# Branch and output matrices multiplied as f32, with new orders on all engines, in a hybrid decoder block

**Profile.** The page is one execution under the profiler, slowest core; times in us unless marked ns, Lnnn a source line. Parts: engine busy times, 40 slices in busy tenths (PEclk is TensorE's granted clock), DMA queues, the critical chain, the costliest instruction groups (busy, mean ns, idle before and its releaser), DMA issues.

```text
span 686.1 us, 6443 instructions; the slowest of 8 cores (680.8 to 686.1 us)
## 1 busy us (share of the span) xinstructions
PE 529.8 (77%) x2018; PEld 271.8 (40%) x2018; DVE 461.7 (67%) x1175; ACT 158.7 (23%) x367; POOL 189.6 (28%) x188
## 2 busy tenths in 40 slices
PE   0999999999898998876975775675766767648775
PEld 0455486454456438852422222222322223213322
DVE  4978866799896996549477476477386486395344
ACT  3673740200040201241112012022021021021112
POOL 0034300000573001423532432432432333324300
PEclk9999999999996999998998997997898898997898
DMA  8995407724899867999999999999999999999992
GB/s 215 283 296 189 150 1 192 238 85 162 247 296 279 315 175 268 305 332 332 341 332 340 331 331 335 333 334 335 341 335 338 333 332 342 337 336 332 329 343 116
DMA packets 34738, 191.90 MB, mean 280 GB/s; under 512 B 3984, under 2 KB 4240, under 8 KB 17424
## 3 DMA queue, kind: packets, MB, share of 16 engines
q0 software_dynamic: 18432, 134.23, 58.0%
q1 hardware_dynamic: 15696, 56.52, 26.9%
q10 hardware_dynamic: 576, 0.74, 0.5%
HBM read 190.95 MB, written 0.52 MB: 279 GB/s over the span
## 4 chain that ended last, share of the span: by engine, by line
PE 32%; DMA 30%; DVE 23%; issue 8%; POOL 3%; ACT 2%; POOLq 0%; ACTq 0%; DVEq 0%; SPq 0%
DMA rows<-in_experts,idx 26%; PE main L920 9%; PE main L881 5%; PE main L883 5%; PE main L882 5%; PE main L1105 4%; DVE junk L1566 3%; DMA more_stage<-in_weights 2%; DVE wf L1199 2%; POOL ws L648 1%; DMA pos<-in_pos 1%; DVE w L1194 1%; DVE match L1552 1%; DMA wf<-in_weights 1%; DVE match L1553 1%
## 5 line engine op out<-in xcount | busy, mean ns | idle before, releaser
L920 PE MATMUL main<-rows,diag 128*128 128x512 f32 x512 | 265.5, 680 | 115.5 <-ACT diag L700 115.5
L1566 DVE CUSTOM_DVE_ANT_0 junk<-rows,x_expert 128x1024 f32<-128x1024 f32 x128 | 154.2, 1225 | 127.5 <-DMA rows<-in_experts,idx 127.2
L920 PEld LDWEIGHTS main<-rows,diag 128*128 128x128 f32 x512 | 109.5, 219 | 270.9 <-ACT diag L700 138.9
L672 POOL DMA_INDIRECT rows<-in_experts,idx x128 | 137.8, 1077 | 252.6 <-PE main L920 204.2
L881 PE MATMUL main<-w,x_turned 128*128 128x512 bf16 (+1 forms) x192 | 68.0, 354 | 19.9 <-DVE w L1194 17.0
L1199 DVE TENSOR_TENSOR wf<-wf 128x1024 bf16<-128x1024 f32 x48 | 62.2, 1362 | 8.9 <-DMA wf<-in_weights 8.3
L882 PE MATMUL main<-w,x_turned 128*128 128x512 bf16 (+1 forms) x192 | 67.8, 353 | 0.0
L883 PE MATMUL main<-w,x_turned 128*128 128x512 bf16 (+1 forms) x192 | 67.8, 353 | 0.0
L855 ACT ACTIVATE gel<-hid 128x4 f32<-128x4 f32 (+2 forms) x37 | 7.6, 205 | 250.4 <-DVE hid L1566 250.4
L700 ACT ACTIVATE diag<-con,fac 128x128 f32<-128x128 f32 x128 | 41.4, 390 | 8.5 <-DVE fac L1157 8.2
L644 POOL TENSOR_TENSOR scan_tmp<-ws,etab 128x512 f32<-128x512 f32 x2 | 6.1, 3043 | 103.3 <-DVE ws L1397 103.3
(11 more groups left out here) (329 smaller groups left out, 615.6 us busy)
## 6 DMA issues: line engine op xcount, KB each, us to landing
wf<-in_weights SPq DMA_DIRECT2D x48, 512.0 KB, 11.2
wf<-in_weights SPq DMA_DIRECT2D x4, 2048.0 KB, 10.1
stage<-in_weights SPq DMA_DIRECT2D x20, 256.0 KB, 11.0
x_turned<-in_x_turned SPq DMA_DIRECT2D x8, 512.0 KB, 9.7
x_rows<-in_x_rows SPq DMA_DIRECT2D x8, 512.0 KB, 12.9
more_stage<-in_weights SPq DMA_DIRECT2D x12, 256.0 KB, 11.2
rows<-in_experts,idx POOLq DMA_INDIRECT x128, 22.4
mem_rows<-in_mem_rows SPq DMA_DIRECT2D x1, 1024.0 KB, 14.3
```

Source lines behind the costliest of these rows:

```text
L672: pool.indirect_dma_start(buf[n % NBUF][:, :], None, ins["experts"], bass.IndirectOffsetOnAxis(idx[:, n:n + 1], 0)).then_inc(got[n % NBUF] ...
L920: mm = pe.matmul(sum_ps[j][:, :], diag[:, n % 8, :], buf[n % NBUF][:, D + j * HALF:D + (j + 1) * HALF], start=n == 0, stop=n == SLOTS - 1)
L1566: dve.tensor_tensor_reduce(junk[:, n % 2, :], buf[n % NBUF][:, 0:D], xe[:, :], 1.0, 0.0, ALU.mult, ALU.add, hid[:, n:n + 1]).then_inc(dott ...
```

**Timings so far.**

| what | value |
|---|---|
| time, median of 3 runs | 681.84 us (681.15 to 682.14) |
| the profiled execution, its time | 687.93 us |
| the profiled execution, span of its slowest core | 686.1 us |
| spans of the 8 cores | 680.8 to 686.1 us |
| PE busy (share of span) | 529.8 us (77%) |
| DVE busy | 461.7 us (67%) |
| ACT busy | 158.7 us (23%) |
| POOL busy | 189.6 us (28%) |
| chain that ended last, by engine | PE 32%, DMA 30%, DVE 23%, issue 8%, POOL 3% |
| the gathers in that chain | 26% |
| DMA moved | 191.90 MB, of it 134.23 MB by the gathers' queue |

**Reference program.**

```
n = rms_norm(x); z = n @ w_in                      # q, k, v, g (512 each), u (256), q_m (256), gates (3 x 1024)
ret = retention(rope(q), rope(k), v); ret = ret / rms(ret) * silu(g)        # 4 heads of 128
ssm = s5(u)              # diagonal complex scan, Re(C x) + D u, gelu, GLU    256 wide
mattn = attention(q_m, mem @ w_mem_kv)                                      # 256 wide
merged = sig(g_R)*(ret @ w_branch_ret) + sig(g_S)*(ssm @ w_branch_s5) + sig(g_M)*(mattn @ w_branch_mem)
h = x + merged @ w_out
q = rms_norm(h) @ w_q                              # 8 heads of 256
idx, w = top 16 of 128 x 128 product keys, per head and token
y = rms_norm(h + sum_k w[k] * gelu(norm(h) . u_exp[idx[k]]) * v_exp[idx[k]])    # 128 experts per token
```

**Modification.**

- The branch matrices and the output matrix are multiplied in f32, one product per 128 rows of weights, straight from the transferred f32 tile (`project_full`). Their low halves, the halved operands (`ret_hl`, `mo_hl`, `ssm_hl`, `mer_hl`) and VectorE's part in them go; ScalarE copies the turned operands out. The list `FULL`, of further matrices for this treatment, is empty.
- The second half of the turning of the S5 states (`unturn`, 1) goes from GpSimd to VectorE.
- The weights that pass through staging come two row blocks (512 KB) per transfer.
- The lists of steps have new orders. One block of rows and a third block of tokens are now transferred ahead of the first weights; the last two gates are multiplied before the S5 output (`y`); the transfer of the second output matrix follows those of two query matrices and of the keys.

```diff
+def pairs(name, first, last):
+    return [("split", UNIT[name], i) for i in range(first, last, 2)]
+
...
 PE_STEPS = [
-    ("pair", "k"), ("pair", "v"), ("pair", "u"), ("state", 0), ("v", 2), ("state", 1), ("u", 2), ("bturn",), ("k", 2), ("k", 3), ("memrow",),
-    ("v", 3), ("v", 4), ("k", 4), ("mv",), ("mk",), ("state", 2), ("lturn", 0), ("lturn", 1), ("state", 3), ("state", 4), ("u", 3), ("u", 4),
-    ("v", 5), ("v", 6), ("u", 5), ("u", 6), ("lturn", 2), ("lturn", 3), ("k", 5), ("k", 6), ("u", 7), ("gm", 0), ("gm", 1), ("uturn",),
-    ("gate", 0), ("gm", 2), ("gm", 3), ("gm", 4), ("k", 7), ("gm", 5), ("gate", 1), ("gm", 6), ("gm", 7), ("bu", 0), ("gate", 2), ("gate", 3),
-    ("q", 7), ("bu", 1), ("hnorm",), ("qkturn", 0), ("state", 5), ("state", 6), ("qkturn", 1), ("ascore", 0), ("ascore", 1), ("score",),
-    ("v", 7), ("g", 7), ("aturn", 0), ("aturn", 1), ("mix",), ("amix",), ("y",), ("rturn",), ("mturn",), ("gate", 4), ("gate", 5), ("br", 0, 2),
-    ("br", 0, 1), ("yturn",), ("br", 1, 2), ("glu",), ("br", 1, 1), ("br", 0, 0), ("br", 1, 0), ("gturn", 0), ("gturn", 1), ("out_half", 0),
-    ("out_half", 1), ("out", 0), ("out", 1), ("hturn", 0), ("hturn", 1), ("wq", 0), ("score2", 0), ("wq", 1), ("score2", 1), ("wq", 2),
-    ("score2", 2), ("wq", 3), ("score2", 3), ("sel", 0), ("xe",), ("wq", 4), ("score2", 4), ("wq", 5), ("score2", 5), ("wq", 6), ("score2", 6),
-    ("wq", 7), ("score2", 7),
+    ("pair", "k"), ("pair", "v"), ("pair", "u"), ("v", 2), ("state", 0), ("k", 2), ("u", 2), ("bturn",), ("state", 1), ("u", 3), ("v", 3),
+    ("v", 4), ("k", 3), ("k", 4), ("state", 2), ("state", 3), ("u", 4), ("mk",), ("memrow",), ("mv",), ("lturn", 0), ("lturn", 1), ("lturn", 2),
+    ("u", 5), ("u", 6), ("lturn", 3), ("k", 5), ("k", 6), ("state", 4), ("gm", 0), ("gm", 1), ("v", 5), ("v", 6), ("gm", 2), ("u", 7), ("gm", 3),
+    ("gate", 0), ("uturn",), ("state", 5), ("gm", 4), ("gm", 5), ("gate", 1), ("gm", 6), ("gm", 7), ("bu", 0), ("gate", 2), ("bu", 1), ("k", 7),
+    ("q", 7), ("gate", 3), ("v", 7), ("qkturn", 0), ("qkturn", 1), ("score",), ("ascore", 0), ("ascore", 1), ("state", 6), ("g", 7),
+    ("aturn", 0), ("aturn", 1), ("mix",), ("gate", 4), ("gate", 5), ("y",), ("amix",), ("rturn",), ("mturn",), ("br", 1, 2), ("yturn",),
+    ("br", 0, 2), ("br", 0, 1), ("glu",), ("br", 1, 1), ("br", 1, 0), ("br", 0, 0), ("gturn", 0), ("gturn", 1), ("out_half", 0), ("out_half", 1),
+    ("out", 0), ("out", 1), ("hturn", 0), ("hturn", 1), ("wq", 0), ("score2", 0), ("wq", 1), ("score2", 1), ("wq", 2), ("score2", 2), ("wq", 3),
+    ("score2", 3), ("wq", 4), ("score2", 4), ("wq", 5), ("score2", 5), ("wq", 6), ("score2", 6), ("wq", 7), ("score2", 7),
 ]
...
 DVE_STEPS = [
-    ("rope", 0), ("x", 0), ("x", 1), ("wq", 0), *split("k", 0, 7), ("rope", 1), *split("k", 7, 8), *split("v", 0, 7), ("k", 0), ("k", 1),
-    *split("v", 7, 8), *split("uq", 0, 4), ("s5", 0), *split("uq", 4, 8), ("x", 2), ("memlo",), ("memdiag",), ("s5", 1), ("x", 3), ("x", 4),
-    *split("mem", 0, 1), ("s5", 2), *split("mem", 1, 3), ("own",), ("s5", 3), ("k", 2), *split("mem", 3, 4), ("bturn",), *split("mem", 4, 8),
-    ("memrow",), ("k", 3), ("own_low",), ("s5", 4), ("mtab", 0), ("k", 4), ("mk",), ("x", 5), ("x", 6), ("mtab", 1), ("mtab", 2),
...
-    *low(("br", 1), 0, 4), ("br", 0, 2), ("br", 0, 1), *low(("out", 0), 0, 1), ("br", 1, 2), ("glu",), ("br", 1, 1), ("br", 0, 0), ("wq", 2),
-    ("score2", 2), ("br", 1, 0), ("gturn", 0), *low(("out", 0), 1, 2), *low(("out", 1), 0, 1), ("gturn", 1), *low(("out", 1), 1, 2),
-    *low(("out", 0), 2, 4), ("wq", 3), ("score2", 3), *low(("out", 1), 2, 4), ("out", 0), ("out", 1), ("hturn", 0), ("hturn", 1), ("sel", 0),
-    ("xe",), ("wq", 4), ("score2", 4), ("wq", 5), ("score2", 5), ("wq", 6), ("score2", 6), ("wq", 7), ("score2", 7),
+    ("rope", 0), ("rope", 1), *split("k", 0, 1), ("x", 0), ("x", 1), *split("k", 1, 8), *split("v", 0, 4), ("x", 2), ("k", 0), ("k", 1),
+    *split("v", 4, 8), *split("uq", 0, 2), ("s5", 0), *split("uq", 2, 8), *split("mem", 0, 4), ("s5", 1), ("x", 3), ("x", 4), ("memlo",),
+    *split("mem", 4, 6), ("k", 2), ("memdiag",), ("s5", 2), ("s5", 3), ("k", 3), *split("mem", 6, 8), ("own",), ("bturn",), ("own_low",),
+    ("s5", 4), ("mtab", 0), ("memrow",), ("k", 4), ("x", 5), ("x", 6), ("mk",), *low(("gate", 0), 0, 4), ("cs", 7), ("mtab", 1), ("mtab", 2),
+    ("gm", 0), ("x", 7), *low(("gate", 2), 0, 3), ("k", 5), *low(("gate", 1), 0, 3), ("gm", 1), *low(("gate", 1), 3, 4), ("k", 6), ("gm", 2),
+    ("gm", 3), ("gm", 4), ("uturn",), *low(("gate", 2), 3, 4), *low(("gate", 3), 0, 1), ("gm", 5), ("gm", 6), ("gm", 7), *low(("gate", 3), 1, 2),
+    ("carry",), *low(("gate", 3), 2, 3), ("scan", 0), *low("q", 0, 3), *low("g", 0, 1), *low("q", 3, 4), *low(("gate", 3), 3, 4), ("k", 7),
+    *low("g", 1, 4), ("q", 7), ("scan", 1), ("ascore", 0), ("ascore", 1), ("score",), *low(("gate", 4), 0, 4), ("unturn", 1, 0),
+    ("unturn", 1, 1), *low(("gate", 5), 0, 4), ("g", 7), ("mix",), ("y",), ("retained",), ("amix",), ("br", 0, 2), ("br", 0, 1), ("br", 1, 2),
+    ("glu",), ("br", 1, 1), ("br", 1, 0), ("br", 0, 0), ("out", 0), ("out", 1), ("hturn", 0), ("hturn", 1), ("sel", 0), ("xe",),
 ]
...
 POOL_STEPS = [
-    ("memsq",), ("rows", 0), ("rows", 1), ("rows", 7), ("rows", 2), ("rows", 3), ("rows", 4), ("rows", 5), ("rows", 6), ("unturn", 0, 0),
-    ("unturn", 0, 1), ("unturn", 1, 0), ("unturn", 1, 1), ("mix",), ("skip",), ("hnorm",), ("wq", 0), ("score2", 0), ("wq", 1), ("score2", 1),
-    ("wq", 2), ("score2", 2), ("wq", 3), ("score2", 3), ("sel", 0), ("xe",), ("wq", 4), ("score2", 4), ("wq", 5), ("score2", 5), ("wq", 6),
-    ("score2", 6), ("wq", 7), ("score2", 7),
+    ("rows", 0), ("rows", 1), ("rows", 7), ("memsq",), ("rows", 2), ("rows", 3), ("rows", 4), ("rows", 5), ("rows", 6), ("unturn", 0, 0),
+    ("unturn", 0, 1), ("mix",), ("skip",), ("hnorm",), ("sel", 0),
 ]
 
 SP_STEPS = [
-    *split("k", 0, 2), ("tokens", 0), ("tokens", 1), *split("k", 2, 8), *split("v", 0, 8), *split("uq", 0, 2), ("memload",), *split("uq", 2, 5),
-    ("rows", 0), *split("uq", 5, 8), ("tokens", 2), ("rows", 1), ("rest",), *split("mem", 0, 4), ("tokens", 3), ("tokens", 4), ("rows", 7),
-    ("rows", 2), ("rows", 3), ("rows", 4), ("rows", 5), ("own",), *split("mem", 4, 8), ("rows", 6), ("tokens", 5), ("tokens", 6), ("tokens", 7),
-    load(("gate", 0)), load(("gate", 1)), load(("gate", 2)), load(("gate", 3)), load("q"), load("g"), load(("gate", 4)), load(("gate", 5)),
-    load(("br", 0)), load(("br", 1)), load(("out", 0)), load(("out", 1)), ("wq_load", 0), ("wq_load", 1), ("wq_load", 2), ("grows",), ("keys",),
-    ("wq_load", 3),
+    ("rows", 0), ("tokens", 0), ("tokens", 1), ("tokens", 2), *pairs("k", 0, 8), *pairs("v", 0, 8), ("rows", 1), ("rest",), *pairs("uq", 0, 8),
+    *pairs("mem", 0, 6), ("memload",), ("tokens", 3), ("tokens", 4), ("rows", 7), ("rows", 2), ("rows", 3), ("rows", 4), ("tokens", 5),
+    *pairs("mem", 6, 8), ("rows", 5), ("rows", 6), ("own",), ("tokens", 6), ("tokens", 7), load(("gate", 0)), load(("gate", 1)),
+    load(("gate", 2)), load(("gate", 3)), load("q"), load("g"), load(("gate", 4)), load(("gate", 5)), load(("br", 0)), load(("br", 1)),
+    load(("out", 0)), ("wq_load", 0), ("wq_load", 1), ("keys",), load(("out", 1)), ("grows",), ("wq_load", 2), ("wq_load", 3),
 ]
 
 LATER = []
...
-               "y": "dve", "yturn": "act", "glu": "dve", "gturn": "dve", "hturn": "dve", "score2": "act"}
+               "score": "dve", "mix": "dve", "rturn": "act", "ascore": "act", "aturn": "act", "amix": "dve", "mturn": "act",
+               "y": "dve", "yturn": "act", "glu": "dve", "gturn": "act", "hturn": "dve", "score2": "act"}
 
...
-    stage = [at("stage", 2048 * i, f"stage{i}", [P, HALF]) for i in range(STAGE)] \
-        + [at("w", 16384 * SLOT[UNIT["mem"]] + 2048 * i, f"more_stage{i}", [P, HALF]) for i in range(MORE_STAGE)]
+    stage = [at("stage", 4096 * i, f"stage{i}", [P, 2, HALF]) for i in range(STAGE // 2)] \
+        + [at("w", 16384 * SLOT[UNIT["mem"]] + 4096 * i, f"more_stage{i}", [P, 2, HALF]) for i in range(MORE_STAGE // 2)]
...
+    def all_turned_back(eng):
+
+        for done in turned_back:
+            eng.wait_ge(done, 1)
+
+    def turn_back(eng, link, s):
+
+        _, ct, half = s
+        c, sn = (etab[:, i, 4 * ct:4 * ct + 4, :].rearrange("p a b -> p (a b)") for i in range(2))
+        wr, wi = ws[:, ct, 0, :], ws[:, ct, 1, :]
+        t0, t1, t2 = (t[:, :] for t in scan_tmp)
+        if half == 0:
+            eng.wait_ge(scanned, ct + 1)
+            if ct:
+                eng.wait_ge(turned_back[0], 1)
+            eng.tensor_tensor(t0, wr, c, ALU.mult)
+            eng.tensor_tensor(t1, wi, sn, ALU.mult)
+            link(eng.tensor_tensor(t2, wr, sn, ALU.mult))
+        else:
+            eng.tensor_tensor(wr, t0, t1, ALU.subtract)
+            link(eng.tensor_tensor(wi, wi, c, ALU.mult))
```

(137 more changed lines are left out.)

42 lines of the change are left out of this document (6 added, 36 removed).

**Predicted.** The unchanged gather of expert rows sets the end, and TensorE's path before it sets its start. Savings of 10.3 us, 2 us added at the start and 1 us saved by orders give -9.3, so 672.5 us, between 665 and 679.5.

**Effect.** Change in run time: +2.0%.

The changed kernel takes 696.66 us (median of 4 runs) where the kernel before takes 681.99 us: ratio 1.0195, 95% interval 1.0161 to 1.0229. It is slower by 13.3 us of 682 by this ratio. One of the four runs, of 702.29 us, was slow, two of its cores at a granted clock of 0.87; it counts in the median of 696.66 us and not in the ratio. The profiled execution took 693.12 us, its slowest core 691.3 us.

The account below looks back on a forecast made before the run.

Parts of the forecast that it names:

- The new orders elsewhere give 1 us.: Step orders other than at the start: taken as saving 1 us.
- An f32 product of 512 columns takes 0.45 us, 7.8 us less for branches and output.: TensorE's branch blocks and output stage: f32 instead of three bf16 products saves 3.6 us and 4.2 us.
- The wait for GpSimd's turning, 2.5 us, goes.: TensorE ahead of the S5 output: gates first and VectorE turning half remove 2.5 of a 2.94 us wait.
- The start costs 2 us.: Kernel start: rows and a third token block ahead of the first weights make TensorE start 2 us later.
- The end follows the front one to one.: TensorE's path before about 259 us: each microsecond taken from it moves the end by one.
- The way to slower that the prediction named: First projections: later weights and paired transfers starve them by 13 us and more, about 685 us; chance of slower 0.09.

Follow-up runs that it names:

- late part of the change alone: Changed kernel with single-row weight transfers and old early orders put back; f32 products, VectorE's turning and late orders stay: 692.61 us, ratio 1.0132.

**Why the prediction was wrong.**

The forecast was 672.5 us, 9.3 us faster; the kernel became 13.3 us slower. The main cause of the loss is a step that the prediction did not price: the new order of transfers and steps in the first 80 us makes TensorE wait, near 65 us, for the norms of two token blocks. With only the transfers of the rows of these two blocks moved ahead of other weights, the changed kernel took 687.07 us, ratio 1.0051 instead of 1.0195, so about 10 of the 13 us hang on that wait (the intervals of the two ratios allow 5 to 14; by the profiles, the slowest core reached the query projection 5.5 us sooner). A second step failed as well: the largest saving forecast, 7.8 us from f32 products, had the wrong sign, and f32 alone cost 4.4 us. Between 9.3 us faster and 13.3 us slower lie 22.6 us; this term would make 12.2 of them, if its cost is the same in the changed kernel, which no run shows.

- **"The new orders elsewhere give 1 us."** This is the step that failed for the loss: the term was put down without a price for what the orders delay. TensorE's idle time from 62 to 80 us rose from 2.4 to 7.3 us (mean of 8 cores; 5.1 to 9.0 us in one piece). The chain is: rows of block 7 land, ScalarE squares them, GpSimd makes three norms in order (of block 7, of the memory, of block 2), ScalarE may read v of block 2 out of PSUM, TensorE may write v of block 3 into the same bank. The new order sends two more row blocks of the memory's weights (512 KB) ahead of these rows, moves the memory's tensors (2 MB) from an earlier place to shortly ahead of them, makes the memory's norm ahead of block 2's, and leaves TensorE with less other work until then; these were not separated. After the stop (8.4 us on the slowest core) the granted clock is at its 1.2 GHz level for some 5 us: products of 512 columns start 0.43 us apart up to 78 us, then 0.22 us. The early part of the change alone (paired transfers and the new orders up to the last projections of the early blocks) cost 8.5 us (ratio 1.0124), and the same two transfers moved took it to 1.0012. How long the stop is differs by core, and the time is that of the slowest: the core where the rows were squared at 57.2 us stopped for 5.1 us, that of 64.0 us for 9.0 us. The other moves did save idle time, 5.7 us over the whole front; the stop ate 4.8 us of it.

- **"An f32 product of 512 columns takes 0.45 us, 7.8 us less for branches and output."** This step failed too: the sign was wrong. (A slip in the sum is small beside it: 16 x 0.23 is 3.7 us, not 3.6.) I read a row "x4 ... 1.88 us" as four products; it is two products with two records each. The page had the check: the gathers' products stand there as x512, and there are 128 gathers of two halves, 256 products. At 0.87 us each the f32 form costs more than three bf16 products at 0.68 us. TensorE's output stage went from 11.3 to 14.0 us, and f32 products alone made the kernel 4.4 us slower (ratio 1.0065, 1.0042 to 1.0088). The output stage was not held up by VectorE's low halves, as I had it: 16 x 0.68 is 10.9 of its 11.3 us. So the VectorE work that goes (20.1 us less busy after the change) was not on the path of the old order. In the new order it would be: with the bf16 products back in the changed kernel TensorE was busy 3.0 us less, but waited 6.2 us more from 225 us on, and the time stayed within the interval (ratio 1.0168, 1.0138 to 1.0198). By the Trainium skill's page "FP8 and Floating Point Precision", section TensorE Precision Notes, a true FP32 product is four passes through the array. The trace agrees: 0.87 us is 3.9 times the 0.225 us from one bf16 product of these sizes to the next.

- **"The wait for GpSimd's turning, 2.5 us, goes."** The wait went, but no run shows that the total gained by it. TensorE's idle time between 205 and 225 us fell from 2.7 us to nothing, and the products of the S5 output took 3.65 instead of 7.0 us on the slowest cores, since the granted clock was 0.50 when they ran before and still up when they began after. On most cores the clock falls all the same, a little later: on the slowest its mean is 0.77 from 221 to 236 us, and the small products behind the S5 output and the first branch blocks run slowly (3.51 us for 16 small products) instead of the gates. On one core it stayed at 1.00 from 220 to 240 us (1.98 us for the same products).

- **"The start costs 2 us."** The size was near: the first product came 3.0 us later. It is not the main cause: the two kernels with the rows sent earlier keep the late start (18.3 and 18.4 us) and come to 1.0012 and 1.0051. What it is worth is not settled: with the start put back, in a kernel with the early part alone, the query projection began 1.3 us sooner in the mean, and the time stayed within its interval (1.0099 against 1.0124).

- **"The end follows the front one to one."** Right: from the first query product to the end every core of every kernel timed here takes 420.6 to 424.3 us (424.7 to 427.4 in the profile of before, an execution that took 6 us more than its timed runs). Of the 13.3 us, the two profiles show 8.9 up to the first product of the query projection on the slowest core; the profile after was of the fastest of its runs.

- **The way to slower that the prediction named**, first projections starved by later weights and paired transfers, looked at the right stretch and at the wrong transfer. From its first product to 62 us TensorE is idle less than before (0.04 against 1.65 us); it was the rows that came late, not the weights.

What stays open: what the changed kernel loses with most of the stop gone (ratio 1.0051, 0.9996 to 1.0107) is as large as the f32 products' own cost (1.0065) within the intervals. The late part of the change alone, old orders ahead of it, came to 1.0132, more than f32 explains. From 80 to 180 us it is idle for 5.4 us against 2.1 before and 0.7 in the changed kernel. Beside that the granted clock differs behind the S5 output: with the late part alone, four cores at a clock of 0.74 from 220 to 240 us reached the query projection at 264.3 to 266.8 us, the four at 0.91 to 1.00 at 256.8 to 259.0 us. In the changed kernel with the rows sent earlier it is the same: the three cores at 1.00 got there at 251.1 to 257.3 us, the five at 0.79 to 0.90 at 257.9 to 263.1 us. That the clock makes this difference is read from the profiles; no run tested it. The paired transfers were not run by themselves.

**What to carry to other kernels.**

When many orders change at once, follow each new transfer order to the last engine that depends on it: a small input (here 512 KB of rows for a norm) behind large ones costs its delay several engines further on, and the slowest core pays the longest delay. Before costing an instruction from a row, count how many records one call of it leaves, against a loop whose length is known. Giving up three bf16 products for one f32 product paid nowhere here: it lost 4.4 us where the engine that makes the halves was off the path, and came out even within the intervals where that engine would have been on it.

**What the runs showed of the hardware.**

- An f32 product with a 128x512 operand leaves two records of 592 ns, 16 products 32 records in 14.0 us: 0.87 us each at the upper clock; three bf16 products take 0.68 us (230.92 to 231.60 in the kernel before).
- GpSimd's operation that raises two numbers per partition to a power (L637) took 0.89 us in the changed kernel and 6.91 us in the one with the rows sent earlier, where VectorE was splitting the token blocks and the memory's tensor, each an operation with two SBUF inputs of 1,024 or 2,048 columns:

```profile
59.96 6.91 POOL L637 TENSOR_TENSOR stat<-stat 128x2 f32<-128x2 f32 x1
```

```profile
59.89 2.61 DVE L1206 TENSOR_TENSOR x_turned<-x_turned 128x1024 bf16<-128x1024 f32 x2 [3.72 <-DMA x_turned<-in_x_turned]
62.38 2.62 DVE L1234 TENSOR_TENSOR mem_t<-mem_t 128x2048 bf16<-128x2048 f32 x1
```

  It lies in the chain to the read-out of v: on that core ScalarE had squared the rows by 59.4 us, but v of block 2 was read at 69.90, and TensorE stopped for 4.07 us. The Trainium skill's page "GPSIMD Engine Reference", section 1. Specifications, names SBUF interfaces shared with VectorE, with contention when VectorE has two SBUF inputs; these rows agree with it, and no run here separated the two engines.
- After a stop of 8.43 us the granted clock stayed low: products ran at the 1.2 GHz level from 73.5 to 78.2 us, and from 71.1 to 75.8 us after one of 4.07 us. On a core that stopped for 2.43 us they ran at the upper level at once (0.38 us each).
- The clock can differ between cores that run the same list: with the late part alone, the 16 small products behind the S5 output took 3.65 us on four cores and 1.98 us on four.
